# Loading the first x tiles of a streaming-encoder trunk from another queue, with fewer waits, and a reordered start of the attention layer

## What was changed

X tile 1 moves from ScalarE's queue to SyncE's, which now asks for tiles 0 to 3 without waits. Tiles 4 to 7 are asked for in Pool's queue, behind both halves of the queries' weights; that queue waits for tile 0 alone. In `gla_first` the filler matmuls grow in number, the decays of tiles 0 and 1 move ahead of and behind the first query, `norm_a(4)` moves behind it, and ScalarE instead of VectorE copies out the transposed tiles 5 and 6.

```diff
-        self.aq = DmaQ(nc, nc.scalar, "aq", 2)
...
-    def turn_pe(self, st):
+    def turn_pe(self, st, eng):
...
-        self.copy_on(self.dve, self.XN[t // 8][:, :, t % 8 * 128:(t % 8 + 1) * 128], pt,
+        self.copy_on(eng, self.XN[t // 8][:, :, t % 8 * 128:(t % 8 + 1) * 128], pt,
...
-        self.aq.dma(self.X[:, 1, :], xv[1], [], self.bX[1])
...
-        for i in range(2, 8):
-            if i % 2 == 0:
-                self.sp.wait(self.bX[i - 2][0].w)
+        for i in range(1, 4):
             self.sp.dma(self.X[:, i, :], xv[i], [], self.bX[i])
...
+        self.pool.wait(self.bX[0][0].w)
         for h in range(2):
-            self.pool.wait(self.bX[2 * h][0].w)
             self.pool.dma(self.Wq[:, :, h * 256:(h + 1) * 256], win[:, :, h * 256:(h + 1) * 256], [], [self.bWq[h]])
+
+        for i in range(4, 8):
+            self.pool.dma(self.X[:, i, :], xv[i], [], self.bX[i])
...
-        self.pool.wait(self.bX[6][0].w)
         self.pool.dma(self.Wr[:, 0], win[:, :, 2048:2560], [], [self.bWr[0]])
...
-        self.busy(6)
+        self.busy(12)
...
-        def turn(i):
-            self.turn_pe(st[i])
+        def turn(i, eng=self.dve):
+            self.turn_pe(st[i], eng)
         for i in range(2):
             norm_a(i)
             norm_b(i)
         turn(0)
-        self.busy(3)
+        self.busy(5)
         turn(1)
-        self.busy(2)
         norm_a(2)
         norm_b(2)
+        self.busy(4)
         norm_a(3)
 
         self.g_gate(0, 0, 2)
         turn(2)
         norm_b(3)
+        self.busy(2)
         self.g_softplus(0)
         self.g_softplus(1)
         turn(3)
+        self.busy(4)
+        self.g_decay(0)
+        self.g_gate(0, 2, 2)
+        self.g_q(0, 0, self.dve)
         norm_a(4)
-        self.g_gate(0, 2, 2)
+        self.g_decay(1)
         norm_b(4)
         self.dve.op(self.gps[1], [self.bGB[0]], lambda: nc.vector.tensor_copy(self.GB[0][:], self.gps[0]))
         self.gps = None
+        norm_a(5)
         self.singles = (0, 1, 2, 3, 4, 5)
-        self.g_q(0, 0, self.dve)
-        self.g_decay(0)
-        norm_a(5)
         self.g_q(0, 1, self.dve)
-        self.g_decay(1)
         norm_b(5)
         turn(4)
         norm_a(6)
         self.g_q(0, 2, self.dve)
-        turn(5)
         norm_b(6)
+        turn(5, self.act)
         norm_a(7)
         self.g_q(0, 3, self.dve)
         norm_b(7)
-        turn(6)
+        turn(6, self.act)
         turn(7)
```

## The computation

```python
h = _rmsnorm(x, a_norm[j])
proj = h @ w_in                      # q | k | v | out-gate r | gate-down gl
log_a = jax.nn.log_sigmoid(gl @ w_gate_up + b_gate) / 16
cum = jnp.cumsum(log_a, axis=2)      # within a chunk of 64 frames
tot = cum[:, :, -1]
k_dec = k * jnp.exp(tot[:, :, None] - cum)
upd = jnp.einsum('bnlhk,bnlhv->nbhkv', k_dec, v)
state = jnp.exp(tot)[..., None] * state + upd       # scan over the chunks
o = jnp.einsum('blhk,bhkv->blhv', q_c, state)
x = x + (rmsnorm_per_head(o) * gn * silu(r)) @ w_out
...
x = x + _conv_ffn(h, f_w_up[i], f_conv[i], f_w_down[i])
```

## The kernel as it stood

| | |
|---|---|
| profiled execution | 1466.2 us; span of its slowest core 1464.9 us |
| three timed runs | 1466.04, 1722.61 and 1762.18 us |
| spans of the 8 cores | 1461.2 to 1464.9 us |
| mean granted TensorE clock of the cores | 0.993 to 0.996 |
| busy: TensorE | 1443.2 us, 99% of the span |
| busy: VectorE, ScalarE, GpSimd | 813.0, 646.5, 68.8 us |
| chain that ended last: TensorE | 95% |

### Profiler output for the unedited kernel

The page is one execution under the profiler, slowest core; times in us unless marked ns, Lnnn a source line. Parts: engine busy times, 40 slices in busy tenths (PEclk is TensorE's granted clock), DMA queues, the critical chain, the costliest instruction groups (busy, mean ns, idle before and its releaser), DMA issues.

```text
span 1464.9 us, 20004 instructions; the slowest of 8 cores (1461.2 to 1464.9 us)
## 1 busy us (share of the span) xinstructions
PE 1443.2 (99%) x6988; PEld 659.3 (45%) x6988; DVE 813.0 (55%) x962; ACT 646.5 (44%) x1109; POOL 68.8 (5%) x103
## 2 busy tenths in 40 slices
PE   7999999999999999999999999999999999999998
PEld 3444444444444444444444444444444444444443
DVE  4247714786554455545586555576555355535567
ACT  5257656776440245024454333345442054204455
POOL 2000000001000010001000001000100001000100
PEclk9999999999999999999999999999999999999999
DMA  8941111275412312431266333167123023402314
GB/s 170 189 153 23 22 45 23 34 103 77 70 15 43 44 15 37 58 44 21 33 106 109 44 44 46 28 112 118 22 37 58 3 42 51 58 7 38 51 48 182
DMA packets 120484, 88.60 MB, mean 60 GB/s; under 512 B 61616, under 2 KB 107969, under 8 KB 120386
## 3 DMA queue, kind: packets, MB, share of 16 engines
q0 software_dynamic: 54480, 49.34, 24.5%
q1 hardware_dynamic: 65762, 37.45, 10.2%
q10 hardware_dynamic: 144, 0.52, 0.2%
HBM read 113.57 MB, written 8.39 MB: 83 GB/s over the span
## 4 chain that ended last, share of the span: by engine, by line
PE 95%; DVE 2%; ACT 1%; issue 1%; DMA 1%; ACTq 0%; DVEq 0%; SPq 0%
PE PS L520 41%; PE PS L444 28%; PE PS L602 11%; PE PS L843 11%; PE PS L901 1%; PE PS L908 1%; PE PS L943 1%; PE PS L972 0%; DMA gamma<-gam 0%; ACT xtm L336 0%; DVE PS L999 0%; PE PS L379 0%; DVE xtm L357 0%; PE PS L889 0%; DVE gl_of_u L1000 0%
## 5 line engine op out<-in xcount | busy, mean ns | idle before, releaser
L444 PE MATMUL PS<-wring_u,ffn_h_u 128*128 128x512 bf16 x1408 | 304.9, 379 | 0.0
L520 PE MATMUL PS<-xna_u,wring_u 128*128 128x512 bf16 x1344 | 292.0, 379 | 0.0
L520 PE MATMUL PS<-xnb_u,wring_u 128*128 128x512 bf16 x1344 | 292.0, 379 | 0.0
L451 DVE TENSOR_TENSOR X<-X,PS 128x512 f32<-128x512 f32 x256 | 173.4, 685 | 154.2 <-PE PS L444 154.0
L539 ACT ACTIVATE ffn_a_u<-PS,vecs_sb 128x1024 f32<-128x1024 f32 x88 | 98.0, 1113 | 262.3 <-PE PS L520 262.3
L444 PEld LDWEIGHTS PS<-wring_u,ffn_h_u 128*128 128x128 bf16 x1408 | 137.8, 98 | 166.1
L520 PEld LDWEIGHTS PS<-xnb_u,wring_u 128*128 128x128 bf16 x1344 | 131.5, 98 | 158.6
L520 PEld LDWEIGHTS PS<-xna_u,wring_u 128*128 128x128 bf16 x1344 | 131.5, 98 | 158.6
L553 ACT ACTIVATE ffn_a_u<-ffn_a_u 128x1024 f32<-128x1024 f32 x88 | 93.0, 1057 | 234.3 <-DVE ffn_a_u L549 234.2
L547 DVE SCALAR_TENSOR_TENSOR ffn_a_u<-ffn_g_u,vecs_sb,ffn_a_u 128x1024 f32<-128x1024 f32 x88 | 113.0, 1284 | 148.7 <-ACT ffn_g_u L543 78.7
L555 DVE TENSOR_TENSOR ffn_h_u<-ffn_a_u,PS 128x1024 bf16<-128x1024 f32 x88 | 107.5, 1221 | 126.1 <-ACT ffn_a_u L553 119.1
(11 more groups left out here) (112 smaller groups left out, 1065.8 us busy)
## 6 DMA issues: line engine op xcount, KB each, us to landing
wring_u<-f_w_up POOLq DMA_DIRECT2D x14, 1024.0 KB, 12.8
wring_u<-f_w_down POOLq DMA_DIRECT2D x44, 256.0 KB, 8.9
X<-x SPq DMA_DIRECT2D x15, 512.0 KB, 6.7
out<-X SPq DMA_DIRECT2D x15, 512.0 KB, 2.7
wring_u<-f_w_up POOLq DMA_DIRECT2D x8, 768.0 KB, 11.7
wring_u<-b_w_in POOLq DMA_DIRECT2D x12, 512.0 KB, 10.1
X<-a_w_out SPq DMA_DIRECT2D x8, 512.0 KB, 10.9
wr_u<-a_w_in POOLq DMA_DIRECT2D x2, 1024.0 KB, 15.3
```

Source lines behind the costliest of these rows:

```text
L444: ins = nc.tensor.matmul(self.PS[:, b, :], Y[:, k, yi * 128:(yi + 1) * 128], w[k].ap[:, n * 512:(n + 1) * 512], start=(k == 0), stop=(k == ...
L451: lambda: nc.vector.tensor_tensor(xs, xs, self.PS[:, b, :], ALU.add))
L520: ins = nc.tensor.matmul(self.PS[:, bank, :], blk.ap[:, kc, q * 128:(q + 1) * 128], self.xn(kc, hh * 8 + t * 4), start=(kc == 0), stop=(kc ...
```

## Expected

The prediction took a chain over all engines (norms, transposes, copies, TensorE waiting) to bind the start. From 1466 us it took 1.5 + 1.2 + 2.5 + 0.9, about 6 us: 1460 us, 8 times in 10 between 1455 and 1467.

## Timing with the edit

About level: a run takes 0.25% less time than it did.

The kernel after takes 1462.1 us and the kernel before 1466.0 us (medians of 11 and 9 runs): 3.9 us less, a ratio of 0.9975, 95% interval 0.9965 to 0.9985. Of the three times of before shown above, 1722.61 and 1762.18 us are runs in which one die was disturbed, and the comparisons leave such runs out.

What follows compares the result with a forecast made beforehand.

Steps and rivals of the forecast that it cites:

- The change acts on the first 41 us alone.: Whole kernel: only the first 41 us change; from 41.4 us on TensorE is hardly ever idle.
- What the start saves should reach the end.: From the start to the end: the saving arrives in full but no more; the whole start is 2.8% of the span.
- The spread: TensorE's copying of the gains, 3.75 us after a 2.91 us wait: twelve fillers let it run partly at higher clock, 1.5 us.
- The clock from 23 to 26 us: 23.0 to 26.4 us, TensorE busy at clock 0.52 after waiting for tiles: filled gaps return up to 1.6 us, counted 1.2.
- Two copies on ScalarE and the new order: 37.0 to 41.4 us, TensorE busy 1.42 us of 4.40, VectorE 3.73: copies and earlier order take out some 2.5 us.
- The clock behind the last transpose: 41.4 to 46.9 us at clock 0.51: 2.7 us return only if TensorE stays busy enough; a third counted, 0.9 us.
- The folds of the gain into the output weights: Last fold before the scan's first keys waits for a transfer, keys follow 1.71 us later; little should be lost.
- The way to slower: Tiles 4 to 7 behind the queries' weights: last at 40 us, transposes end 5 us later, 1471 us; over 2% slower: 0.02.

## Afterwards

### Why the prediction was right, and which of its terms were not

- **The outcome.** The kernel became 3.9 us faster (1466.0 to 1462.1 us), where 6 us were forecast and 1460 us named. On the slowest cores the start gave 2.1 us up to the first scaled tile, lost 0.4 us up to the fourth transpose, and gave 1.6 us up to the eighth and 1.1 us behind it. The named range of 1455 to 1467 us also holds the time of before, so that landing in it proves little. The main cause is two things that have to come together at the first keys of the scan. TensorE gets there 4.4 us earlier, in good part because its clock no longer falls between the fourth and the fifth transpose: with the filler matmuls of before (results that nobody reads) the clock fell there on three cores and the kernel took 1463.9 us. And VectorE has folded the gain into the output weights in time, because every weight is asked for earlier: with one wait put back ahead of the weights' requests the kernel took 1464.0 us. Either alone gives almost nothing: with the new loading alone the kernel took 1464.9 us, and with all but the new loading 1465.1 us, both with intervals that hold no change.
- **"The change acts on the first 41 us alone."** This step failed. With that one wait put back the start kept its times, and TensorE lost 3.6 to 4.1 us on three cores at the first keys, at 78.6 to 80.8 us.
- **"What the start saves should reach the end."** This held. The slowest core reaches its first out-gate 4.4 us earlier (50.96 to 46.55 us), its first keys 4.4 us earlier, and its end 4.2 us earlier. It holds only with the new loading: without it TensorE waits up to 2.6 us at the first keys.
- **The spread (TensorE copies the norm's gains to all partitions), counted as 1.5 us, by more fillers ahead of it.** The size came out: 3.75 us became 2.08, and the first scaled tile comes 2.1 us earlier. But the fillers were not needed for it: with the new loading alone six of eight spreads took 3.75 us again, and the first scaled tile still began at 9.98 us at the latest, against 11.79 before and 9.96 after, because the spread began earlier (5.02 to 6.12 us on all cores, before 6.03 to 7.96). Part of the gain was then spent again on the way to the fourth transpose, which comes 1.6 us earlier. On four cores the clock falls there: on the slowest the five fillers ahead of the second transpose take 2.34 us, at a granted clock of 0.52 from 11.0 to 14.1 us, and the second transpose begins 2.94 us behind the first instead of 2.14. With the fillers of before put back the first scaled tile began at 10.17 us at the latest, so that the spread is no more than a small part of their worth.
- **The clock from 23 to 26 us, counted as 1.2 us.** Right, and it is where the fillers pay. Before, on the slowest core, the second gate took 1.86 us and the first query 2.63 us at a granted clock of 0.52, the lower of the two levels (1.2 of 2.4 GHz); after, they take 1.04 and 1.90 us at 1.00. That is 1.55 us, of which the four new fillers ahead of them take 0.8 us again (fourth to fifth transpose 9.15 us with them, 8.34 without). TensorE had been waiting for tiles before the clock fell, by 1.50 and 0.94 us. With the fillers of before put back the clock was 0.50 from 20 to 28 us on the slowest core and the kernel took 1463.9 us: 1.8 us of the 3.9 hang on the fillers. The Trainium skill, "TensorE: Matmul & The Clock Gate", Part 1, says that the gate knows only half and full rate and that its setting follows how busy TensorE has recently been. The trace agrees on the two levels: five fillers took 2.34 us at one and 1.25 us at the other.
- **Two copies on ScalarE and the new order, counted as 2.5 us.** This is the term that was mis-sized. From the fourth to the eighth transpose, where it and the term before it were counted at 3.7 us together, 1.6 us came. With order and copies of before put back the kernel took 1462.4 us, so the term is worth 0.3 us, within the noise, beside the new fillers. Without them it was worth more: the new loading with the new order took 1463.9 us, the new loading alone 1464.9 us. Between 16 and 34 us the clock was down for a while on three cores in the first, on all eight in the second: order and fillers partly do the same work, and each hides what the other is worth. ScalarE needs 1.01 us for a copy that VectorE does in 0.69, and the copy of tile 5 stands in front of the square of tile 7. VectorE waits 0.41 us for that tile's root, and TensorE 1.87 us for the tile: a part of the work that left VectorE came back as a wait for ScalarE.
- **The clock behind the last transpose, counted as 0.9 us, if TensorE stays busy enough.** The size came out, by luck: last transpose to first out-gate took 11.27 us and takes 10.14, but TensorE is still busy for only 1.99 us of the 5.10 at the last transposes, and the clock still falls behind them. On the one core where it did not, the same stretch took 8.45 us; on the other seven 9.78 to 11.32. What decides it was not tried.
- **The folds of the gain into the output weights, named as a limit from which little would be lost.** The statement held, but the loading that makes it hold was not in the sum, and it is worth as much as the fillers or more. The chain is long: the values' weights land, SyncE's queue then asks for the output weights (54.51 us after, 61.13 before, on the slowest cores), they land, and VectorE folds. In the kernel after the last fold ahead of the first keys is over 4.02 us before them. With one wait put ahead of the weights' requests (28.8 instead of 9.75 us on the same core), and the start otherwise unchanged, folds held the first keys back on VectorE, TensorE waited 3.6 to 4.1 us on three cores, and the kernel took 1464.0 us: 1.9 us. With the whole loading of before it took 1465.1 us, 3.0 us. The 1.1 us between the two fit the first out-gate, which then comes 1.3 us later at the latest; that they come from it was not shown apart.
- **The way to slower (tiles 4 to 7 land too late behind the queries' weights).** It did not come. The tiles landed a median of 16.2 us after their requests, which begin at 7.63 us on the slowest core, and ScalarE waits for none of them. With a wait for tile 7 in the same queue, that wait ended at 28.82 us on the same core, not at the 40 us feared. The Trainium skill, "DMA: Bandwidth & Descriptors", section "Two DMAs through the same engine are not ordered", says that within one queue a DMA engine starts descriptors in order, though they may end otherwise. The trace agrees as far as landings show it: the out-gates' weights, asked for directly behind the tiles, landed a median of 27.1 us after their requests, the tiles 16.2 us.
- **Open.** Which of the earlier fillers holds the clock was not tried; the four behind the fourth transpose are not needed for it, since without them it stayed at 1.00 from 16 to 34 us on all cores and the kernel took 1460.9 us. Nor were the copies tried apart from the order.

### What to carry to other kernels

When two chains meet at one instruction, undoing each part of a change says more than adding each part alone: here the loading and the rest by themselves measured about 1 us each, with intervals that hold no change, and together 3.9 us. Taking the loading back lost 3.0 us, taking the fillers back 1.8 us. Follow a load to the instruction that finally needs it, even 50 us and three transfers later, before calling an early request worthless. Fillers that hold the clock are paid for in TensorE's own time, so each should be tried without. A part that measures as nothing may only be doing what another part does already. And before a copy moves to another engine, look at what stands behind it in that engine's queue.

### What the runs showed that had not been expected

The granted clock in the windows does not tell everything at the very start: on the slowest core of the kernel after it reads 1.00 from 2.3 to 6.3 us, while the first twelve fillers took 5.28 us (0.44 us each) and five fillers at 9.52 us took 1.25 us (0.25 us each). On five other cores the same twelve took less, down to 4.07 us on core 1, so that the cores of one launch leave the start up to 1.2 us apart (spread at 6.31 to 7.51 us).

With few fillers the fall of the clock is not the same on all cores: with the fillers of before in the kernel after, three cores had 0.50 from 20 to 26 us, one of them already from 14 us, and five had 1.00 from 14 to 34 us. As the time is that of the slowest core, one core with such a stretch is enough.
